# Moving the weight loads of a convolution's product from SyncE's queue to GpSimd's

### What does this kernel compute?

```python
def conformer_conv(x, w_pw1, b_pw1, w_dw, b_dw, ln_g, ln_b, w_pw2, b_pw2):
    a = jax.nn.glu(x @ w_pw1 + b_pw1, axis=-1)          # 1024 -> 2 x 1024
    y = lax.conv_general_dilated(                        # depthwise, 31 taps, causal
        a, w_dw[:, None, :].astype(a.dtype), window_strides=(1,),
        padding=((CONV_WIDTH - 1, 0),),
        dimension_numbers=('NWC', 'WIO', 'NWC'),
        feature_group_count=D_MODEL) + b_dw
    y = jax.nn.silu(layernorm(y, ln_g, ln_b))
    return y @ w_pw2 + b_pw2                             # 1024 -> 1024
```

### What was edited?

All weight tiles from the seventh of `conv_in` to the last of `conv_out` (positions 6 to 23 of these 24) are now issued by GpSimd, in a loop at the end of its program, each after the same wait for its slot as before. They have semaphores of their own, one per slot, so that the counts of the two queues don't mix (`NTH` counts them apart). Fourteen of them were issued in the rounds of the shifted rows, four ahead of those. SyncE goes from the last round directly to the tiles of the next stage.

```diff
+POOL_TILES = range(TILE0["conv_in"] + RAW_RING, LATE)
+NTH = {_t: sum(raw_slot(_u) == raw_slot(_t) and (_u in POOL_TILES) == (_t in POOL_TILES) for _u in range(_t + 1))
+       for _t in range(TILE0["end"])}
...
+        pool_raw_in = [sem(f"pool_raw_in{i}") for i in range(RAW_RING)]
...
-            at = TILE0["conv_in"] + 10
-            load_tiles(TILE0["mem_k"], at)
+            load_tiles(TILE0["mem_k"], POOL_TILES[0])
             for m in range(KC - 1):
...
-                load_tiles(at + 2 * m, at + 2 * m + 2)
-            load_tiles(at + 2 * (KC - 1), TILE0["end"])
+            load_tiles(LATE, TILE0["end"])
...
-                    act.wait_ge(raw_in[raw_slot(u)], 16 * NTH[u])
+                    act.wait_ge((pool_raw_in if u in POOL_TILES else raw_in)[raw_slot(u)], 16 * NTH[u])
...
+            for t in POOL_TILES:
+                pool.wait_ge(w_lo_ready, BEFORE[t] + 1)
+                dma(raw_tile(t), A["weights"][t]).then_inc(pool_raw_in[raw_slot(t)], 16)
```

More of the change, by code:

```diff
@@ L159 @@
     _last[raw_slot(_t)] = _t
-NTH = {_t: sum(raw_slot(_u) == raw_slot(_t) for _u in range(_t + 1)) for _t in range(TILE0["end"])}
+POOL_TILES = range(TILE0["conv_in"] + RAW_RING, LATE)
+NTH = {_t: sum(raw_slot(_u) == raw_slot(_t) and (_u in POOL_TILES) == (_t in POOL_TILES) for _u in range(_t + 1))
+       for _t in range(TILE0["end"])}
 HID0 = {"hidden0": 0, "hidden1": 16, "ffn_hidden0": 32}
```

### What did one profiled run look like?

One profiled execution on the slowest core, in us unless ns is written; L12 is line 12 of the kernel. 1 busy time (PEld: TensorE's weight loads), 2 busy tenths in 40 slices (PEclk: granted clock), 3 DMA queues, 4 the chain that ended last, 5 costly groups with the idle time before them and its releaser, 6 DMA issues.

```text
span 858.8 us, 14131 instructions; the slowest of 8 cores (850.1 to 858.8 us)
## 1 busy us (share of the span) xinstructions
PE 821.1 (96%) x5492; PEld 702.4 (82%) x5492; DVE 558.9 (65%) x1012; ACT 441.0 (51%) x838; POOL 10.5 (1%) x18
## 2 busy tenths in 40 slices
PE   5999999999999999999999999679999999999996
PEld 5877878989889899999999987478999999953332
DVE  5647547559657698998888775269888877530001
ACT  6753324547645466644666544257666665431220
POOL 1100200000000000000000000000000000000000
PEclk9999999969999999999999999889999999999999
DMA  8808601515565156766676476508998777799994
GB/s 267 266 27 192 138 25 55 176 56 172 188 195 173 49 173 194 201 238 202 215 217 204 140 206 172 173 25 253 328 339 307 237 242 230 229 327 340 318 342 171
DMA packets 53330, 171.85 MB, mean 200 GB/s; under 512 B 6880, under 2 KB 12976, under 8 KB 53264
## 3 DMA queue, kind: packets, MB, share of 16 engines
q1 hardware_dynamic: 52208, 167.59, 61.7%
q0 software_dynamic: 1056, 3.36, 2.4%
HBM read 168.29 MB, written 2.64 MB: 199 GB/s over the span
## 4 chain that ended last, share of the span: by engine, by line
PE 78%; DMA 7%; DVE 7%; ACT 3%; issue 3%; SPq 1%; DVEq 0%; ACTq 0%
PE ps L760 29%; PE ps L762 13%; PE ps L868 7%; PE ps L752 3%; DMA glu_rows<-glu 3%; PE ps L828 3%; PE ps L829 3%; PE ps L830 3%; PE ps L754 3%; PE ps L753 3%; DMA raw_more<-in_weights 2%; DMA raw<-in_weights 2%; DVE w_lo L2031 1%; PE ps L1066 1%; PE ps L935 1%
## 5 line engine op out<-in xcount | busy, mean ns | idle before, releaser
L2031 DVE TENSOR_TENSOR w_lo<-raw,w_hi 128x1024 fp32r<-128x1024 f32 x177 | 214.3, 1219 | 16.1 <-ACT w_hi L1507 15.8
L1507 ACT ACTIVATE w_hi<-raw 128x1024 fp32r<-128x1024 f32 x177 | 184.3, 1049 | 55.2 <-PE ps L830 31.4
L760 PE MATMUL ps<-h_x,w_hi 128*128 128x444 f32 (+1 forms) x624 | 196.2, 377 | 5.5 <-DVE h_x L2585 4.7
L762 PE MATMUL ps<-h_x,w_lo 128*128 128x222 f32 (+1 forms) x624 | 164.1, 263 | 0.0
L760 PE MATMUL ps<-a_x,w_hi 128*128 128x444 f32 x448 | 142.6, 379 | 0.6 <-DVE a_x L2064 0.6
L760 PEld LDWEIGHTS ps<-h_x,w_hi 128*128 128x128 f32 x624 | 119.8, 192 | 13.2 <-issue 5.2
L762 PEld LDWEIGHTS ps<-h_x,w_lo 128*128 128x128 f32 x624 | 121.9, 195 | 0.0
L762 PE MATMUL ps<-a_x,w_lo 128*128 128x222 f32 x448 | 118.0, 263 | 0.0
L760 PE MATMUL ps<-mid_x,w_hi 128*128 128x384 f32 x352 | 100.9, 360 | 1.6 <-DVE mid_x L2064 1.4
L760 PEld LDWEIGHTS ps<-a_x,w_hi 128*128 128x128 f32 x448 | 84.3, 188 | 8.3 <-issue 1.2
L762 PE MATMUL ps<-mid_x,w_lo 128*128 128x192 f32 x352 | 88.1, 250 | 0.0
(11 more groups left out here) (319 smaller groups left out, 1196.5 us busy)
## 6 DMA issues: line engine op xcount, KB each, us to landing
raw<-in_weights SPq DMA_DIRECT2D x195, 512.0 KB, 4.4
raw_more<-in_weights SPq DMA_DIRECT2D x52, 512.0 KB, 8.9
raw_last<-in_weights SPq DMA_DIRECT2D x30, 512.0 KB, 15.6
raw_token<-in_weights SPq DMA_DIRECT2D x20, 512.0 KB, 17.4
raw_hidden<-in_weights SPq DMA_DIRECT2D x8, 512.0 KB, 11.2
rep<-glu_rows SPq DMA_DIRECT2D x28, 99.5 KB, 2.5
band_bias<-bias_rows POOLq DMA_DIRECT2D x1, 1536.0 KB, 18.5
h_past<-in_x_past SPq DMA_DIRECT2D x2, 580.0 KB, 12.2
```

The lines of the kernel that those rows point to most:

```text
L760: mm(ps[:, o % 4, 0:2 * n].rearrange("p (a n) -> p a n", a=2), w_hi[:, t % RING, s], both(k), start=first, stop=False, skip_group_check=True)
L762: return mm(ps[:, o % 4, 0:n], w_lo[:, t % RING, s], x_hi[:, k, c0:c0 + n], start=False, stop=last, skip_group_check=True)
L1507: A_(w_hi[:, u % RING, :], raw_tile(u), ACT.Copy).then_inc(w_hi_ready, 1)
L2031: V.tensor_tensor(w_lo[:, u % RING, :], raw_tile(u), f32(w_hi[:, u % RING, :]), ALU.subtract)\
```

### How fast was the old version?

| of the kernel before | |
|---|---|
| median of three runs | 861.07 us |
| the profiled execution's own time, and its span | 860.66 us, 858.8 us |
| spans of the eight cores | 850.1 to 858.8 us |
| PE busy, PEld busy | 821.1 us (96%), 702.4 us (82%) |
| DVE, ACT, POOL busy | 558.9 us, 441.0 us, 10.5 us |
| PE busy in 520 to 528, 528 to 536, 536 to 549, 549 to 560 us | 8.00, 7.68, 5.04, 11.00 us |
| TensorE's granted clock in the same four stretches | 1.00, 1.00, 0.95, 0.75 |
| median time from issue to landing: `raw` (512 KB), `rep` (99.5 KB), `glu_rows` (112 KB, in this stage) | 4.4, 2.5, 4.9 us |
| GpSimd's transfer `band_bias` to `bias` (1,536 KB), issue to landing | 18.5 us |

### What was expected?

TensorE bounds the stage until about 536 us, then waits for SyncE's rows. Waiting 6.5 us plus half rate 2.6 us gone, 9.5 us with a shorter landing: 861.07 - 9.5 = 851.5 us, 8 in 10 between 847 and 858 us.

### Did it help?

The edit saved 1.0% of the run time.

The changed kernel took 851.46 us (median of six runs) against 859.61 us for the kernel before in six runs beside it: a ratio of 0.9900, 95% interval 0.9875 to 0.9926, so 8 to 9 us less. The forecast was 851.5 us, with 847 to 858 us as its range. In some executions the cores of one die run longer at a lower granted clock; the times and ratios in this document leave those out.

The account below looks back on a forecast made before the run.

Parts of the forecast that it names:

- Who was late: Convolution stage: TensorE bound by its own work until about 536 us, then waiting for shifted rows twice, 9.0 us in all.
- Where the queue falls behind: SyncE's queue near 527 us: a round of 8.47 us against a block about every 7.9 us, so the round is longer.
- The size of the wait: TensorE's waits for shifted rows: 6.5 of the 9.0 us gone, as the last rows land about 6.5 us earlier.
- Half rate after the wait: TensorE's first taps after the long wait: 5.35 us at half rate against 2.76 us later, so 2.6 us back.
- the price of the round: SyncE's rounds: weight loads take 0.95 us of a round, 5.5 us over five rounds, which the change takes out.
- perhaps 1 us more: SyncE's shifted reads: perhaps 1 us gained beyond the 5.5 us because nothing is ahead of the reads.
- The rival of slow GpSimd transfers: GpSimd's loads at 6.2 us per 512 KB starve the product by some 15 us, about 866 us; slower by over 0.5%: 0.07.
- The rest of the kernel keeps the gain: After the convolution stage: later loads wait for tiles to be used, so the rest moves up with TensorE, giving 851.5 us.

### Why the total was right and the mechanism half wrong

**The main cause.** SyncE's queue moves the convolution's rows in a serial round: it stores a block, waits for the landing and reads the rows back shifted. The kernel before let its bulk loads go only when this round came to them: two 512 KB weight tiles right behind the reads of a block, directly ahead of the store of the next block, whose landing the queue then waited for. From the second on a store landed in 4.8 to 6.0 us, where it takes 1.7 to 2.2 with all those loads left out (means of the cores). The queue fell behind, and TensorE waited for shifted rows. The change cured this by letting each load go when its slot is free; the last of them is then issued 4.0 us ahead of the last store, not directly ahead of it. The number that shows it: with the loads on GpSimd but tied again to the landing of each store, the kernel took 863.17 us, 1.0045 times the kernel before (1.0016 to 1.0075), against 0.990 for the change. The convolution's stage, from the first gated block to the last tap, was 71.8 us against 61.1 with the change and 67.6 before it; 6.6 of those 10.7 us are the later issue of the last reads, 3.5 their slower landing beside the last pair.

**Who was late.** The forecast said that TensorE is bound by its own work until about 536 us and then waits for rows twice. That held: its weight loads waited 9.0 us for rows on core 0 before and 2.1 us after (7.6 and 2.5 us as the mean of the cores), and in neither profile did TensorE wait directly for weights for more than 0.3 us.

**Where the queue falls behind.** The forecast set a round of 8.47 us against a block every 7.9 us and took the queue's round for the longer one throughout. TensorE's taps in fact came every 8.3 us in that stretch (499.6, 507.9, 516.2, 524.5 us on core 0), about as long as a round. The lag was built up before: the third, fourth and fifth store started 2.4, 6.5 and 8.3 us after their block was gated, while blocks were gated every 5.1 to 6.6 us, and it stayed at 7.5 to 7.9 us. The change took little from it there (2.2, 5.3 and 7.7 us); it won most at the end, where the last store starts 5.4 us after its block instead of 7.9 and lands in 3.1 us instead of 5.4.

**The size of the wait.** Forecast: 6.5 of 9.0 us gone. Measured: 6.9 us on that core, 5.1 us as the mean. Right in size.

**Half rate after the wait.** Forecast: 2.6 us back. The first taps after the last rows took 5.35 us before and 2.83 us after, and the longest weight load of the taps fell from 173 to 178 ns on seven cores to 112 to 115 ns on all. The step is right, the size a little less than forecast as the mean of the cores: about 2.0 us, as the 64 taps after a long wait took 4.3 to 5.4 us on seven cores before (core 7: 2.8) and 2.8 us on all after. With 5.1 us less waiting that makes 7.1 us, against 6.5 us of stage. On core 0 before, TensorE ran no matmul from 545 to 548.66 us, the granted clock was 0.50 (1.2 GHz) through the next 5.35 us of taps, and 1.00 (2.4 GHz) from 556.38 us; after the change it is 1.00 through all taps of the stage's end, 536 to 549 us on core 6. The Trainium skill ("TensorE: Matmul & The Clock Gate", section "What's actually happening") says that the throttled state is the default and activity releases it. The trace agrees: the clock was at its lower level after the idle stretch and rose behind 5.35 us of taps, and with the stall gone, so is the slow stretch.

**The step that failed** is the price of the round: "0.95 of it goes to the loads", summed to 5.5 us of issue time, as the reason why the last rows come 6.5 us earlier. The last reads did go out 5.6 us earlier (47.0 against 52.6 us from the first store). But when 4.2 us of issue time were put back with two 64-byte transfers a round, they went out only 0.6 us later and the stage grew by 0.1 us: 854.85 us, ratio 0.991 (0.9877 to 0.9943) to the kernel before. So of the 5.6 us about 5 belong to when the loads are let go, and less than 1 to their issue time (in five rounds 3.5 us had been put back, and the loads had taken 5.1). And with the loads tied to the rounds, the stage with that issue time was not longer than without it (69.6 against 71.8 us). In a serial round an added microsecond can come out of the wait behind it: with the 4.2 us put back, the seven stores landed in 30.5 us instead of 34.2. The two traces alone mislead: in five rounds 5.1 us of load issue disappear and 2.1 us of waiting behind the stores come in, as if issue time were all that was won. Only the runs separate what is issued from when the bytes are let go.

**GpSimd's queue as such** had no part in the gain. With all loads left on SyncE, issued between the store and the wait for its landing, the kernel took 852.44 us, ratio 0.9899 (0.9864 to 0.9933), stage 60.3 us. The Trainium skill ("DMA: Bandwidth & Descriptors", section "Issuing engines are not separate DMA queues") says that transfers from different engines run on the same 16 DMA engines and interleave, and that issuing from several saves only the sequencer's time, usually small beside the transfer. The runs agree: a queue of their own did not shield the rows (the seven stores took 40.4 us to land with the loads tied, against 33.7 before), and the sequencer's time, put back beside free loads, cost 0.1 us of stage.

**The term "perhaps 1 us more" for reads with nothing ahead of them** did not come: the reads' median landing rose from 2.5 us (core 0 before) to 3.9 us (core 0 after), since the freed loads now run beside them. The last store instead came quicker, 3.6 against 5.4 us from its issue to the reads (mean of cores), as GpSimd's last load is issued 4.0 us ahead of it, where SyncE's last pair was issued directly ahead.

**The rival of slow GpSimd transfers** did not happen. Its tiles landed in 5.1 us at the median, against 4.4 for SyncE's over the whole kernel before and 5.0 in this stage on core 0; ScalarE's waits for weights in the stage went from 13.1 us (mean of cores) to none. The 6.2 us per 512 KB taken from its one large early transfer was too dear. That ScalarE waited 13.1 us for weights before the change was not in the forecast at all; it is the other face of the same late release. The gate of the last block came 1.7 us earlier after the change (46.4 against 48.1 us); how much of that is earlier weights was not separated, but from the third on every store started 2.2 us or more after its gate (means of the cores), so earlier gates are not what moved the rows.

**The rest of the kernel keeps the gain.** Right: from the last taps to the end it took 299.9 us before and 299.4 after. The stage gives 6.5 us as the mean of the cores and 8.4, 8.3 and 8.0 us on the three cores that were slowest before; the whole kernel 8 to 9 us.

**Luck.** That 851.46 us fell within 0.1 us of the forecast is luck. The forecast took 9.5 us from 861.07 us; measured were 8.2 us from 859.61 us, the median of the kernel before over six runs. The reads' earlier issue had been put at 6.5 us and was 5.6, almost all of it for another reason than the forecast gave.

### What carries over to other kernels?

When a queue runs a serial round (store, wait for landing, read back), look at which bulk transfers it releases just ahead of the transfer that it waits for, and put them right behind that transfer, or let them go as soon as their buffers are free; here either was worth 1%, and a queue of their own without that was worth nothing. Don't price a queue's round by the issue times in it: add dummy issues without bytes, and tie the bytes to the round without the issues, and see which one moves the end.

### What did the hardware show that was not expected?

The landing of a 112 KB store depends strongly on what was let go shortly before it. By the medians of the cores it took 1.7 to 2.4 us with no weight loads beside it, 2.6 to 4.2 us with a pair of 512 KB tiles issued right behind it in the same queue, and 4.8 to 5.9 us with the pair directly ahead of it. Beside GpSimd's free-running loads it took 4.3 to 6.1 us, and 5.9 to 7.1 us with a pair released on GpSimd's queue at the landing of the store before. And time added to the rounds cost next to nothing: with free-running loads and 4.2 us added, the seven stores landed 3.7 us quicker in sum and the stage grew by 0.1 us; with the tied pairs and 5.3 us added, they landed 6.4 us quicker and the stage was 2.2 us shorter, which is within the spread of the cores.
